# Home pair moved to the eleventh place, shared products moved, experts' sums taken from unsplit f32 rows

**Profiler page.** One profiled execution on the slowest core, in us unless ns is written; L12 is line 12 of the kernel. 1 busy time (PEld: TensorE's weight loads), 2 busy tenths in 40 slices (PEclk: granted clock), 3 DMA queues, 4 the chain that ended last, 5 costly groups with the idle time before them and its releaser, 6 DMA issues.

```text
span 1609.2 us, 22408 instructions
## 1 busy us (share of the span) xinstructions
PE 1562.5 (97%) x8258; PEld 793.3 (49%) x8258; DVE 537.7 (33%) x1328; ACT 339.4 (21%) x688; POOL 149.0 (9%) x241
## 2 busy tenths in 40 slices
PE   7999899999999999999999999989999999999998
PEld 5775544344444443466665754554443444444435
DVE  2157522222222222351434335462222122222226
ACT  2211122121221221221222221022211122122222
POOL 0241100000000000000111011020000000000000
PEclk9999999999999999999999999999999999999999
DMA  9733999999989999973577586589999998999990
GB/s 293 271 115 152 361 402 420 420 421 419 419 362 420 420 420 419 386 264 105 177 241 242 192 281 236 200 344 403 421 420 420 414 417 352 421 420 420 421 366 30
DMA packets 121756, 536.18 MB, mean 333 GB/s; under 512 B 17897, under 2 KB 29545, under 8 KB 73936
## 3 DMA queue, kind: packets, MB, share of 16 engines
q1 hardware_dynamic: 98599, 470.88, 73.6%
q0 software_dynamic: 21216, 61.12, 10.5%
q10 hardware_dynamic: 1872, 3.22, 0.6%
HBM read 526.15 MB, written 23.87 MB: 342 GB/s over the span
## 4 chain that ended last, share of the span: by engine, by line
PE 84%; DMA 8%; DVE 5%; issue 1%; ACT 1%; SPq 1%; DVEq 0%; POOLq 0%; ACTq 0%
PE ps L1373 24%; PE ps L1402 12%; PE ps L1157 11%; PE ps L1187 9%; DMA weights<-in_w_exp_up 7%; PE ps L1313 6%; PE ps L1366 4%; PE ps L1309 2%; PE ps L1386 2%; PE ps L1395 1%; PE ps L1066 1%; DVE x_tok L2491 1%; PE ps L1563 1%; PE ps L1330 1%; PE ps L1044 1%
## 5 line engine op out<-in xcount | busy, mean ns | idle before, releaser
L1373 PE MATMUL ps<-weights,x_feat 128*64 128x512 f32 x1856 | 408.9, 593 | 10.9 <-DMA weights<-in_w_exp_up 8.4
L1373 PEld LDWEIGHTS ps<-weights,x_feat 128*64 128x64 f32 x1856 | 134.6, 137 | 276.0 <-issue 276.0
L1402 PE MATMUL ps<-weights,arena 128*64 128x512 f32 x992 | 226.5, 599 | 0.9 <-ACT arena L1593 0.9
L1157 PE MATMUL ps<-x_feat,weights 128*128 128x288 f32 x800 | 203.6, 412 | 1.1 <-ACT x_feat L1593 1.1
L1157 PEld LDWEIGHTS ps<-x_feat,weights 128*128 128x128 f32 x800 | 154.3, 195 | 43.6 <-issue 3.8
L2247 DVE CAST split<-state 128x1024 fp32r<-128x1024 f32 (+1 forms) x66 | 44.7, 677 | 325.0 <-ACT state L1593 325.0
L2244 DVE SCALAR_TENSOR_TENSOR arena<-arena,ps 128x256 f32<-128x256 f32 x64 | 30.8, 481 | 348.7 <-ACT arena L1823 348.7
L2644 POOL DMA_INDIRECT arena<-x_rows,arena x64 | 63.6, 994 | 876.7 <-DVE arena L2237 833.4
L1593 ACT ACTIVATE state<-ps 128x512 f32<-128x512 f32 x132 | 78.8, 597 | 283.6 <-PE ps L1402 261.2
L1402 PEld LDWEIGHTS ps<-weights,arena 128*64 128x64 f32 x992 | 65.7, 136 | 132.2 <-issue 130.9
L1823 ACT ACTIVATE arena<-ps 128x256 f32<-128x256 f32 x64 | 24.5, 383 | 430.7 <-PE ps L1373 404.3
(11 more groups left out here) (311 smaller groups left out, 1323.9 us busy)
## 6 DMA issues: line engine op xcount, KB each, us to landing
weights<-in_w_exp_gate SPq DMA_DIRECT2D x124, 1024.0 KB, 13.5
weights<-in_w_exp_up SPq DMA_DIRECT2D x124, 1024.0 KB, 16.5
weights<-in_w_exp_down SPq DMA_DIRECT2D x124, 1024.0 KB, 15.0
weights<-in_w_in_c SPq DMA_DIRECT2D x24, 1024.0 KB, 7.7
arena<-in_state_ret POOLq DMA_DIRECT2D x20, 512.0 KB, 5.2
out_ret_sample<-arena POOLq DMA_DIRECT2D x20, 512.0 KB, 6.4
weights<-in_w_in_a SPq DMA_DIRECT2D x8, 1024.0 KB, 10.2
weights<-in_w_ple_gate SPq DMA_DIRECT2D x8, 1024.0 KB, 18.1
```

What stands on the lines that cost most here:

```text
L1157: last = pe.matmul(ps[:, 0:T], lhs(c), XT[:, c, :], start=(c == 0), stop=(c == n - 1))
L1373: last = pe.matmul(ps[64 * s:64 * s + 64, :], XGT[u][:, c, 64 * s:64 * s + 64], rhs, start=(c == 0), stop=(c == KC - 1))
L1402: last = pe.matmul(ps[64 * s:64 * s + 64, :], HT[u][:, c, 64 * s:64 * s + 64], wd[s][:, c, 512 * n:512 * n + 512], start=(c == 0), stop=(c ...
```

**Old kernel.**

| what | value |
|---|---|
| time, median of 3 (lowest to highest) | 1610.71 us (1609.38 to 1612.32) |
| the profiled execution's own time | 1611.03 us |
| its span | 1609.2 us |
| mean granted TensorE clock | 0.992 of full speed |
| PE busy, share of span | 1562.5 us, 97% |
| PEld busy | 793.3 us, 49% |
| DVE busy | 537.7 us, 33% |
| ACT busy | 339.4 us, 21% |
| HBM read and written | 526.15 and 23.87 MB |
| rate in a 40 us slice of the MoE loops | 420 GB/s in most, DMA engines 99% busy |

**Task.**

```python
def expert_step(acc, ew):
    wg, wu, wd, gcol = ew
    h = jax.nn.silu(xt @ wg) * (xt @ wu)
    return acc + gcol[:, None] * (h @ wd).astype(F32), None
acc, _ = lax.scan(expert_step, jnp.zeros((T, D), F32), (w_eg, w_eu, w_ed, gates.T))
shared = ((jax.nn.silu(xt @ w_sg) * (xt @ w_su)) @ w_sd).astype(F32)
return (acc + shared).astype(x.dtype).reshape(B, L, D)
...
x = layer_norm(ALPHA * x + f, W['ln2_g'][i], W['ln2_b'][i])
gate = jax.nn.sigmoid((x @ W['w_ple_gate'][i]).astype(F32))
x = (x.astype(F32) + gate * (p[i] @ W['w_ple_proj'][i]).astype(F32)).astype(x.dtype)
```

**Change tried.** The home pair stands at place 10 (from 0). The shared expert's down products stand behind the 18th pair. The sums of the prompt tokens are one f32 product of the one-hot matrix with YF itself; the split on DVE, its two waits and its second buffer are gone, and the one-hot matrix is held as f32. The first half of the projection's weights has a buffer of its own in the freed space and is loaded ahead of the loop, the second half still behind the home pair.

```diff
-HOME = 16
+HOME = 10
...
+SHARED_AT = 9
...
-        YLOW = sb("y_low", 1024, F32R)
-        TOH = sb("token_rows", 2 * T, F32R)
+        PROJb = sb("projection", 1024)
+        TOH = sb("token_rows", 2 * T)
...
-        PROJ = HOME_UP[1][:, 0:2048].rearrange("p (f n) -> p f n", f=2)
+        PROJ = PROJb[:, :], HOME_UP[1][:, 0:1024]
...
-        YHI, YLO = SPLIT[:, :], YLOW[:, :]
...
                             sp.dma_start(SHD, A["w_sh_down"][l, 0:P, :]).then_inc(sem("shared_down_in"), 16)
+                            sp.dma_start(PROJ[0], A["w_ple_proj"][l, 0:P, :]).then_inc(sem("projection_in"), 16)
...
                 sp.wait_ge(bank_full[0], base[0] + uses(0, HOME, 1))
-                for f in range(2):
-                    sp.dma_start(PROJ[:, f, :], A["w_ple_proj"][l, P * f:P * f + P, :]).then_inc(sem("projection_in"), 16)
+                sp.dma_start(PROJ[1], A["w_ple_proj"][l, P:2 * P, :]).then_inc(sem("projection_in"), 16)
...
-                            last = pe.matmul(PS[TS * q:TS * q + TS, 7, 0:256], TOK[u][:, SEQ:T].bitcast(F32),
+                            last = pe.matmul(PS[TS * q:TS * q + TS, 7, 0:256], TOK[u][:, SEQ:T],
                                              YF[:, 256 * q:256 * q + 256], start=start, stop=stop, skip_group_check=True)
                         return last
-                    for y in (YHI, YLO):
-                        last = pe.matmul(bank((f"sum{l}", j, n)), TOK[u][:, P * j:P * j + P], y[:, 512 * n:512 * n + 512],
-                                         start=start and y is YHI, stop=stop and y is YLO, skip_group_check=True)
-                    return last
+                    return pe.matmul(bank((f"sum{l}", j, n)), TOK[u][:, P * j:P * j + P], YF[:, 512 * n:512 * n + 512],
+                                     start=start, stop=stop, skip_group_check=True)
...
                             pe.wait_ge(sem("token_onehot", l), pr)
-                            pe.wait_ge(sem("y_split", l), pr)
...
                 two_pairs(0)
-                with pe.Fori(1, HOME // 2 - 2) as it:
+                with pe.Fori(1, HOME // 2 - 1) as it:
                     two_pairs(it)
+                for it in range(HOME // 2 - 1, HOME // 2 + 1):
+                    two_pairs(it)
+                with pe.Fori(HOME // 2 + 1, SHARED_AT) as it:
+                    two_pairs(it, True)
                 shared_down()
-                for it in range(HOME // 2 - 2, HOME // 2 + 1):
-                    two_pairs(it)
-                with pe.Fori(HOME // 2 + 1, PROJECT_AT) as it:
+                with pe.Fori(SHARED_AT, PROJECT_AT) as it:
                     two_pairs(it, True)
                 early_projection()
...
-                    dve.wait_ge(bank_free[0], base[0] + uses(0, pr, 2))
-                    dve.wait_ge(bank_free[1], base[1] + uses(1, pr, 2 if tail else 3))
-                    y_high().then_inc(sem("y_high", l), 1)
-                    dve.wait_ge(sem("y_high", l), pr + 1)
-                    y_low().then_inc(sem("y_split", l), 1)
```

More of the change, by code:

```diff
@@ L1344, in early_projection @@
                                 for q in range(4):
-                                    cols = PROJ[:, c, :].rearrange("p (n q x) -> p n q x", n=2, q=4)[:, :, q, :]
+                                    cols = PROJ[c].rearrange("p (n q x) -> p n q x", n=2, q=4)[:, :, q, :]
                                     last = pe.matmul(PS[TS * q:TS * q + TS, b, 0:256].rearrange("p (n x) -> p n x", n=2),
@@ L1348, in early_projection @@
                                 continue
-                            last = pe.matmul(PS[:, b, :], PT[:, c, o:o + r], PROJ[:, c, 512 * n:512 * n + 512],
+                            last = pe.matmul(PS[:, b, :], PT[:, c, o:o + r], PROJ[c][:, 512 * n:512 * n + 512],
                                              start=(c == 0), stop=(c == 1))
@@ L1506, in _ @@
                 pe.wait_ge(sem("token_onehot", l), PAIRS)
-                pe.wait_ge(sem("y_split", l), PAIRS)
+                pe.wait_ge(bank_free[0], base[0] + LOOP_USES[0])
                 for j in range(2):
                     end(sums(j, 0, 1, True), (f"sum{l}", j, 0))
-                for b in range(3):
+                for b in range(1, 3):
                     pe.wait_ge(bank_free[b], base[b] + LOOP_USES[b])
-                pe.wait_ge(sem("y_split", l), PAIRS + 1)
                 end(sums(0, 1, 1, True), (f"sum{l}", 0, 1))
@@ L1533, in _ @@
                             down(0, 1, halves_of(last_panels[2]), PS[:, 1, :]).then_inc(sem("ov_y", l), 1)
-                            pe.wait_ge(sem("ov_yc", l), s + 1)
+                            pe.wait_ge(sem("ov_y_copied", l), s + 1)
                             for j, n in ((0, 0), (0, 1), (1, 0), (1, 1)):
@@ L1547, in project @@
                     for n in range(2):
-                        tok((f"pw{l}", j, n), lambda c: PT[:, c, o:o + r], lambda c: PROJ[:, c, 512 * n:512 * n + 512], r, 2)
+                        tok((f"pw{l}", j, n), lambda c: PT[:, c, o:o + r], lambda c: PROJ[c][:, 512 * n:512 * n + 512], r, 2)
                 def gate_logits(j, n):
@@ L2244, in hidden @@
                 return STT(HH[u], HS[u], META[u][:, 0:1], PS[:, 0, DE:2 * DE], ALU.mult, ALU.mult)
[L2246 to L2250, removed]
             base = GRP[(f"moe{l}",)]
@@ L2365, in experts_dve @@
                         hidden(0).then_inc(sem("ov_hidden", l), 1)
[L2366 to L2369, removed]
                         dve.wait_ge(sem("ov_summed", l), s + 1)
```

**Forecast.** In the expert loops PE, at 16.0 us a pair, was to become dearer than the weight transfers at 15.0 us and set the pace: 1610.7 + 92 for dearer sums - 24 of waiting = 1679 us, range 1666 to 1691 us.

**Outcome.** Run time went up by 5.4%.

| | before | after |
|---|---|---|
| time, median (lowest to highest) | 1610.05 us (1608.88 to 1612.32) | 1697.39 us (1696.67 to 1698.8) |
| ratio to before, 95% interval | | 1.0543 (1.0529 to 1.0556) |
| span of the profiled execution | 1609.2 us | 1697.0 us |
| PE busy | 1562.5 us | 1663.1 us |
| DVE busy | 537.7 us | 414.7 us |

The kernel became 5.4% slower. The medians of before are those of the runs made beside this comparison, the spans those of the profiled executions.

A forecast was written before the change was run, and what follows sets the result against it.

The forecast's parts named there:

- The direction: Whole kernel: slower by over 0.2%, chance 0.94; within 0.2% 0.03, faster by over 0.2% 0.03.
- the main term: Sums in the expert loops: plain f32 products lengthen PE's pair by 1.43 us to 16.0 us, adding 92 us over 64 pairs.
- what comes back: Expert loops: PE's waiting on weights goes, 12 us a layer, 24 us in all.
- a pace of 15.0 us a pair: Second half of a loop: PE keeps the transfers' pace, 6.29 MB at 420 GB/s; PE alone needs 14.56 us.
- hidden waiting: Expert loops: PE waits on weights 0.44 us a pair over some 18 pairs of a layer, hidden in modelled ends.
- The moves: Home pair, shared products and projection's half: move transfers and PE work about, mattering little once PE sets the pace.
- The rival: Expert loops: plain products issue as closely as split ones, earlier home pair saves part of 24 us; 1600 us, faster 0.03.
- DVE's relief: Splits taken off DVE: give next to nothing, because PE waited only 1.6 us for them.

**Why the prediction was wrong, and where it held.**

**The direction and the main term held.** The forecast was 1679 us: 1610.7 us, 92 us more for dearer sums on PE, and 24 us of waiting on weights given back. The measured loss is 87 us, and its main cause is the plain f32 products: put in with the home pair and the shared products in their old places, they took the kernel to 1698.4 us, and with half of the sums plain it took 1647.8 us, against 1610.8 us before. In the timeline the two blocks of sums of a pair went from 1.01 and 1.10 us to 1.72 and 1.81 us. In fp32r the high part and the low part stream the 512 columns about once each, 0.23 us apart behind the first; a plain product is two instructions of 0.43 to 0.45 us each. At a mean granted clock of 0.99 of full speed, 2.4 GHz, 0.43 us come to about two cycles for each of the 512 columns, four with both instructions, where the two fp32r products together need about two (0.23 us each). These cycle counts are estimates from the distances of starts.

The Trainium skill says in "FP8 and Floating Point Precision", section "TensorE Precision Notes", that true FP32 makes four passes through the array, the products of the high and low halves of both operands. The trace agrees: 0.86 us for a plain product in the first block (1.72 us for two), 3.7 times the 0.23 us of an fp32r one (3.4 times the mean of its block, 0.25 us). The kernel's split had made only the two passes with the one-hot matrix, whose zeros and ones need no low half; that two are enough is argued from the code and was not measured.

**The step that failed: "what comes back", 24 us.** The prediction took 64 gate and up instructions in each 30 us for a pace of 15.0 us a pair, that of the transfers, and set 0.44 us of hidden waiting on 18 pairs of each loop. That pace was not there. In the stretches that it was read from, the gate and up blocks of the kernel before start at 442.45, 457.01 and 471.57 us, 14.56 us apart, and the changed kernel shows the same 64 instructions in a 30 us stretch with a pair of 16.13 us. Nor is 15.0 us the distance where PE did wait: at the end of the first loop two waiting blocks stand 15.79 us apart. Between the waits PE ran at its own pace; the waiting was in a few pairs, at the 10th to 12th and at the loop's end, and most of it was on the page already, as 10.8 us of idle time in front of the gate and up products. The loops show what came back. Thirty periods in each loop hold sums and lie between its first and last gate and up blocks; 29 grew by 1.57 us and the last by 1.39 us, which makes 93.8 us for both loops. The loops grew by 80.5 us, so about 13.4 us came back in place of 24. That is 10.6 us of the miss, and the step that put the time out of the range: without it the kernel would have stood at 1686.8 us, under the upper end of 1691 us.

**The main term was too small by a little.** The pair grew by 1.57 us, not by 1.43. The blocks themselves grew by 1.42 us, as forecast. The rest is the two gaps ahead of them, 0.08 and 0.07 us longer, which the prediction left out. With 1.84 us more at the end of each loop the price is 93.8 + 3.7 = 97.5 us, 5.5 us above the 92.

**What is left over.** The spans differ by 87.8 us; the growth of the loops and of their ends makes 80.5 + 3.7 = 84.2 us. The remaining 3.6 us lie outside the loops, and their cause was not traced. 1.3 us of them stand ahead of the first loop, in code that the change hardly touches; its first block starts at 184.57 us in the kernel before, at 185.91 us in the changed one, at 184.41 us with the plain products and the moves undone, and at 182.47 us with half of the sums plain, so this is within the scatter of the runs. Nearly all of the rest, 2.3 us, stands between the first loop's end and the second loop. The same stretch was 1.3 us longer than before with the moves alone and 0.3 us longer with the plain products and the moves undone.

**The moves held as forecast.** The new places of the home pair and the shared products were said to matter little once PE sets the pace. With them alone, on the split products, the kernel took 1610.5 us, ratio 0.9997 (0.9987 to 1.0006). Even where weights still were waited for, the time shows no saving: the idle time in front of the gate and up products went from 10.8 to 9.1 us, and in the first loop it moved to the loop's end. The second loop was 2.4 us shorter, but 1.75 us of new idle time stood ahead of the projection behind it. The rival, that an earlier home pair saves part of the waits, thus gets no support from the time either. Why the waits mostly only move was not settled.

**DVE's relief held.** The work taken off DVE, 123 us of busy time (537.7 to 414.7 us), was off the path, but for 1.6 us that PE had waited for it in all, at the ends of the two loops.

**What to carry to other kernels.**

Before a split product is replaced by a plain one, take the price of the plain form from an f32 product of the same shape that the trace already has, by the distance of starts, and add the gaps ahead of the block. Where one operand needs no low half, such as the one-hot matrix here, the split form can be the cheaper one on the engine that sets the pace (1.0 to 1.1 us against 1.7 to 1.8 us for two sums), and work saved on an engine with idle time didn't pay for it. A pace is read from the starts of consecutive blocks; a count in fixed stretches can be the same at two different periods.

**What the hardware showed that was not expected.**

The gaps ahead of a block of products changed with its form: behind the transposes the first plain product started after 1.00 us where the fp32r one started after 0.92, behind the transposed hidden rows after 0.34 us in place of 0.27, together 0.15 us a pair, or 9 us over 60 pairs. Cutting the products in two pieces of 256 columns cost a pair 0.02 us only (16.15 us against 16.13), with twice the weight loads.
